# Indexer scores: two heads taken together, the low-part product of each in its own half of the array's rows

**Trace summary.** The page is one execution under the profiler, slowest core; times in us unless marked ns, Lnnn a source line. Parts: engine busy times, 40 slices in busy tenths (PEclk is TensorE's granted clock), DMA queues, the critical chain, the costliest instruction groups (busy, mean ns, idle before and its releaser), DMA issues. The chain is left out here.

```text
span 3869.5 us, 83373 instructions
## 1 busy us (share of the span) xinstructions
PE 3581.7 (93%) x32524; PEld 3092.2 (80%) x32524; DVE 2298.8 (59%) x5832; ACT 2063.5 (53%) x4636; POOL 773.2 (20%) x657
## 2 busy tenths in 40 slices
PE   5999999989899989979788999987999999999899
PEld 4777899978777778867566897976788888888787
DVE  6100110057799983320599999968677777777422
ACT  5222211146788872212586667554677777777411
POOL 3222100011566650002004425315100000000000
PEclk9999999989999999989899999988999999999999
DMA  5332321197433414453413363346644443342332
GB/s 192 112 119 108 126 65 65 46 204 175 100 68 78 111 47 140 139 181 126 100 33 123 123 169 131 110 160 209 149 100 100 89 100 85 82 100 59 137 124 81
DMA packets 336558, 441.65 MB, mean 114 GB/s; under 512 B 18344, under 2 KB 255528, under 8 KB 326824
## 3 DMA queue, kind: packets, MB, share of 16 engines
q1 hardware_dynamic: 271416, 343.72, 33.3%
q10 hardware_dynamic: 64768, 92.81, 6.5%
HBM read 272.37 MB, written 164.10 MB: 113 GB/s over the span
## 5 line engine op out<-in xcount | busy, mean ns | idle before, releaser
L1331 PEld LDWEIGHTS s_o<-s_v,s_pT 128*64 128x64 f32 x13056 | 402.2, 138 | 90.3 <-issue 69.6
L1331 PE MATMUL s_o<-s_v,s_pT 128*64 128x64 f32 x13056 | 437.0, 224 | 20.9 <-issue 20.9
L215 PE MATMUL s_acc<-s_wh,s_hT 128*128 128x256 f32 (+1 forms) x1408 | 428.0, 304 | 6.2 <-ACT s_parts L638 3.1
L216 PE MATMUL s_acc<-s_wl,s_hT 128*128 128x256 f32 (+1 forms) x1408 | 427.6, 304 | 0.0
L217 PE MATMUL s_acc<-s_wh,s_hT 128*128 128x256 f32 (+1 forms) x1408 | 427.2, 303 | 0.0
L1498 ACT ACTIVATE s_probs<-s_probs,s_nmx 128x512 f32<-128x512 f32 (+3 forms) x640 | 416.9, 657 | 11.3 <-DVE s_nmx L1544 11.3
L1316 PE MATMUL s_s<-s_kh,s_qs 128*128 128x512 f32 (+3 forms) x944 | 378.7, 404 | 40.6 <-DMA s_qs<-fm 18.3
L215 PE MATMUL s_acc<-s_hT,s_wh 128*128 128x512 f32 x880 | 351.4, 399 | 54.8 <-DVE s_wl L314 25.7
L1533 DVE CUSTOM_DVE_ANT_0 s_probs<-s_s,s_scores 128x512 f32<-128x512 f32 (+3 forms) x640 | 371.5, 607 | 7.7 <-PEq L91 7.2
L2304 DVE TENSOR_SCALAR_CACHE_REDUCE s_scratch<-s_scores,s_thr 128x384 uint8<-128x384 f32 (+4 forms) x320 | 365.3, 1209 | 1.1
L216 PE MATMUL s_acc<-s_hT,s_wh 128*128 128x512 f32 x880 | 348.2, 396 | 0.0
(11 more groups left out here) (254 smaller groups left out, 7757.8 us busy)
## 6 DMA issues: line engine op xcount, KB each, us to landing
fm<-s_parts ACTq DMA_DIRECT2D x120, 512.0 KB, 2.8
s_qs<-fm SPq DMA_DIRECT2D x58, 512.0 KB, 6.5
s_y<-y SPq DMA_DIRECT2D x32, 640.0 KB, 5.8
y<-s_g SPq DMA_DIRECT2D x18, 1024.0 KB, 5.4
kc<-s_parts SPq DMA_DIRECT2D x32, 512.0 KB, 3.8
s_kh<-kc SPq DMA_DIRECT2D x30, 512.0 KB, 10.3
s_kl<-kc SPq DMA_DIRECT2D x30, 512.0 KB, 12.3
s_w<-in_o_fm SPq DMA_DIRECT2D x25, 512.0 KB, 4.6
```

The lines of the kernel that those rows point to most:

```text
L215: nc.tensor.matmul(out, sh, mh, start=(j == 0), stop=False)
L216: nc.tensor.matmul(out, sh, ml, start=False, stop=False)
L1331: last = nc.tensor.matmul(o_ps[r:r + HD, 0:HD], pT[:, x * P + r:x * P + r + HD], v[:, g.u.kbs[g.a + x], vc:vc + HD], start=(g.first and x ...
```

**Old kernel.**

- device time, median of 3 runs: 3863.45 us (3850.46 to 3867.71)
- profiled execution's span: 3869.5 us
- TensorE (PE) busy, whole span: 3581.7 us (93%)
- VectorE (DVE) busy, whole span: 2298.8 us (59%)
- ScalarE (ACT) busy, whole span: 2063.5 us (53%)
- scoring stage: first load issued, first and last clip started: 1856.20, 1865.0, 2032.9 us
- scoring stage: VectorE's multiply-adds (L2231), first and last started: 1893.3, 2036.1 us

**Task.**

```python
def dsa_sparse_attention(q, c_kv, w_uk, w_uv, q_idx, k_idx, w_idx):
    ...
        isc = jax.nn.relu(jnp.einsum('bqhd,bsd->bqhs', qib, k_idx).astype(jnp.float32))
        isc = jnp.einsum('bqh,bqhs->bqs', wib.astype(jnp.float32), isc) * idx_scale
        isc = jnp.where(admissible[None], isc, -jnp.inf)
        top_val, top_idx = lax.top_k(isc, top_k)
    ...
```

**Modification.** Two heads are now taken together, unit by unit. A second pair of query tiles holds the odd head with its halves swapped (low part above, high part below). The product with the high keys stays one of 128 rows per head. The product with the low keys uses only the high part of the queries: 64 rows, the upper ones for the even head and the lower ones for the odd, and the two are issued one after the other into different PSUM tiles. The product of low queries with low keys is no longer computed. The loads of a pair of heads are four instead of two, the weights' two parts come in separate loads (the low part into clip buffers 2 and 3), and VectorE adds the odd head's unit right after the even head's, into the same scores.

```diff
@@ -2135,17 +2135,21 @@
 def index_scores(nc, c, fm, scores):
 
     pieces = [(b, a, m) for b in range(2, NT) for a, m in chunks(b + 1, PB)]
-    per_head = len(pieces)
-    units = [(h, b, a, m) for h in range(I_HEADS) for b, a, m in pieces]
+    pairs = [(hp, b, a, m) for hp in range(I_HEADS // 2) for b, a, m in pieces]
+    per_pair = len(pieces)
+    units = [(2 * hp + x, b, a, m) for hp, b, a, m in pairs for x in range(2)]
     EARLY = 6 * P
-    first_late = [(b + 1) * P > EARLY for _, b, _, _ in units].index(True)
+    first_late = [(b + 1) * P > EARLY for _, b, _, _ in pairs].index(True)
     with Scope(nc) as sc:
-        qs = [sc.sb(f"qs{k}", [P, S], F32R) for k in range(2)]
+
+        qs = [[sc.sb(f"qs{k}{x}", [P, S], F32R) for x in range(2)] for k in range(2)]
         kh = sc.sb("kh", [P, S], F32R)
         kl = sc.sb("kl", [P, S], F32R)
-        w_rows = sc.sb("w_rows", [I_HEADS, 2, S])
+        w_rows = sc.sb("w_rows", [I_HEADS, S])
         w = sc.sb("w", [P, NT, I_HEADS])
-        pos = [sc.sb(f"pos{k}", [P, PIECE]) for k in range(4)]
+        clips = sc.sb("clips", [P, 4, PIECE])
+        pos = [clips[:, k, :] for k in range(4)]
+        w_low = clips[0:I_HEADS, 2:4, :].rearrange("h a t -> h (a t)")
         s_ps = [sc.ps(f"s{k}", [P, PIECE]) for k in range(4)]
         loaded = sc.sems("loaded", 2)
         early_in = sc.sem("early_in")
@@ -2160,10 +2164,12 @@
         with nc.Block() as block:
             @block.sync
             def _(sp):
-                def load_queries(h, x0, x1, arrived):
-                    for n, rows in enumerate(head_rows(fm, 0, h // 2, h % 2, FM1["qi"])):
-                        sp.dma_start(qs[h % 2][n * HD:(n + 1) * HD, x0:x1].bitcast(F32), rows[:, x0:x1]
-                                     ).then_inc(arrived, 16)
+                def load_queries(hp, x0, x1, arrived):
+                    for x in range(2):
+                        for n, rows in enumerate(head_rows(fm, 0, hp, x, FM1["qi"])):
+                            half = n ^ x
+                            sp.dma_start(qs[hp % 2][x][half * HD:(half + 1) * HD, x0:x1].bitcast(F32), rows[:, x0:x1]
+                                         ).then_inc(arrived, 16)
 
                 def load_keys(x0, x1, arrived):
                     for r in range(2):
@@ -2173,40 +2179,51 @@
 
                 load_keys(0, EARLY, early_in)
                 load_queries(0, 0, EARLY, early_in)
-                sp.dma_start(w_rows[:], fm[:, FM1["ki"] * P + HD:FM1["ki"] * P + HD + I_HEADS, :].rearrange(
-                    "n h t -> h n t")).then_inc(w_in, 16)
+                w_row = FM1["ki"] * P + HD
+                for n, t in enumerate((w_rows[:], w_low)):
+                    sp.dma_start(t, fm[n, w_row:w_row + I_HEADS, :]).then_inc(w_in, 16)
                 load_keys(EARLY, S, keys_in)
                 load_queries(0, EARLY, S, keys_in)
-                for h in range(1, I_HEADS):
-                    if h >= 2:
-                        sp.wait_ge(scored, (h - 1) * per_head)
-                    load_queries(h, 0, S, loaded[h % 2])
+                for hp in range(1, I_HEADS // 2):
+                    if hp >= 2:
+                        sp.wait_ge(scored, (hp - 1) * per_pair)
+                    load_queries(hp, 0, S, loaded[hp % 2])
 
             @block.tensor
             def _(pe):
-                pe.wait_ge(early_in, 96)
-                for ui, (h, b, a, m) in enumerate(units):
-                    if h and ui % per_head == 0:
-                        pe.wait_ge(loaded[h % 2], (h - 1) // 2 * 32 + 32)
-                    if ui == first_late:
-                        pe.wait_ge(keys_in, 96)
-                    if ui == 3:
+                pe.wait_ge(early_in, 128)
+                for n, (hp, b, a, m) in enumerate(pairs):
+                    if hp and n % per_pair == 0:
+                        pe.wait_ge(loaded[hp % 2], (hp - 1) // 2 * 64 + 64)
+                    if n == first_late:
+                        pe.wait_ge(keys_in, 128)
+                    if n == 1:
                         pe.wait_ge(w_sum, 1)
                         for t in range(NT):
                             last = nc.tensor.transpose(s_ps[3][:, t * I_HEADS:(t + 1) * I_HEADS],
-                                                       w_rows[:, 0, t * P:(t + 1) * P], c.ident[0:I_HEADS, 0:I_HEADS])
+                                                       w_rows[:, t * P:(t + 1) * P], c.ident[0:I_HEADS, 0:I_HEADS])
                         last.then_inc(w_turned, 1)
                         pe.wait_ge(w_made, 1)
-                    if ui >= 4:
-                        pe.wait_ge(clipped, ui - 3)
-                    for x, wd in chunks(m * P, BANK):
-                        last = score_group(nc, s_ps[ui % 4][:, x:x + wd], qs[h % 2], kh, kl, b, a * P + x, wd)
+                    for x in range(2):
+                        if n >= 2:
+                            pe.wait_ge(clipped, 2 * n + x - 3)
+                        for k, wd in chunks(m * P, BANK):
+                            nc.tensor.matmul(s_ps[(2 * n + x) % 4][:, k:k + wd], qs[hp % 2][x][:, b * P:(b + 1) * P],
+                                             kh[:, a * P + k:a * P + k + wd], start=True, stop=False)
+                    for k, wd in chunks(m * P, BANK):
+                        for x in range(2):
+                            rows = slice(x * HD, (x + 1) * HD)
+                            last = nc.tensor.matmul(s_ps[(2 * n + x) % 4][:, k:k + wd],
+                                                    qs[hp % 2][x][rows, b * P:(b + 1) * P],
+                                                    kl[rows, a * P + k:a * P + k + wd], start=False, stop=True)
                     last.then_inc(scored, 1)
 
             @block.scalar
             def _(act):
                 for ui, (h, b, a, m) in enumerate(units):
-                    act.wait_ge(scored, ui + 1)
+                    act.wait_ge(scored, ui // 2 + 1)
+                    if ui == 2:
+                        act.wait_ge(w_sum, 1)
                     if ui >= 4:
                         act.wait_ge(added, ui - 3)
                     nc.scalar.activation(pos[ui % 4][:, 0:m * P], s_ps[ui % 4][:, 0:m * P], ACT.Relu
@@ -2214,8 +2231,8 @@
 
             @block.vector
             def _(dve):
-                dve.wait_ge(w_in, 16)
-                nc.vector.tensor_tensor(w_rows[:, 0, :], w_rows[:, 0, :], w_rows[:, 1, :], ALU.add
+                dve.wait_ge(w_in, 32)
+                nc.vector.tensor_tensor(w_rows[:], w_rows[:], w_low, ALU.add
                                         ).then_inc(w_sum, 1)
                 dve.wait_ge(w_turned, 1)
                 nc.vector.tensor_scalar(w[:], s_ps[3][:, 0:NT * I_HEADS].rearrange("p (t n) -> p t n", t=NT),
@@ -2227,7 +2244,7 @@
                     if h == 0:
                         nc.vector.tensor_scalar(dst, src, w[:, b, h:h + 1], None, ALU.mult).then_inc(added, 1)
                     else:
-                        dve.wait_ge(added, ui - per_head + 1)
+                        dve.wait_ge(added, ui if h % 2 else ui - 2 * per_pair + 2)
                         nc.vector.scalar_tensor_tensor(out=dst, in0=src, scalar=w[:, b, h:h + 1], in1=dst,
                                                        op0=ALU.mult, op1=ALU.add).then_inc(added, 1)
 
```

**Outcome.** Run time went up by 0.55%.

The changed kernel takes 3885.85 us (median of 5 runs, 3875.42 to 3889.73) against 3861.87 us for the kernel before over its 5 runs: ratio 1.0055, 95% interval 1.004 to 1.007, about 24 us slower. The profiled execution's span is 3887.9 us.

What follows compares the result with a forecast made beforehand. The prediction took VectorE to pace the scoring stage, so saved TensorE work gains nothing. Dependent waits of 9 us less 1 us in the first pair gave 8 us slower, less 1 us slack: 3870 us, range 3858 to 3883.

Steps and rivals of the forecast that it cites:

- the forecast's sum: Scoring stage: 9 us lost in the last three pairs of heads, 1 us gained in the first, less 1 us slack.
- general slack: Whole change: 1 us taken off the net loss of 8 us.
- the price of that wait: VectorE, odd heads' multiply-adds: about 0.14 us per dependent unit, 9 us in the last three pairs, 3 us in the first.
- TensorE's supply: Scoring stage: TensorE's time stays below VectorE's even if the low-part products do not overlap, so it adds nothing.
- a falling clock: Rival: a less busy TensorE loses clock and paces the stage, about 3920 us; 0.14 for any slowdown over 0.5%.
- The opening: First pair of heads: 9 us saved by interleaving, less 5 us for load bytes and 3 us of waits: about 1 us gained.

**Why the prediction was wrong.**

**What paced the stage was read rightly.** The forecast said that VectorE paces the scoring stage and that taking work from TensorE removes nothing from the path. Before the change VectorE was busy without a pause for 144.15 us, 154 multiply-adds. Putting the saved rows back cost nothing: with all products over 128 rows again the changed kernel's stage took 197.6 us against 202.8. The half-row products of two heads do run side by side (at full clock four of 512 columns take from 2041.56 to 2042.12 us, 0.56 us, where four full ones take 0.90), and the kernel became slower by 24 us (3885.85 against 3861.87, ratio 1.0055, 1.004 to 1.007). The direction was right, and for the forecast's reason; the size was not: 3870 us was forecast, with a range up to 3883. In the stage the forecast's sum is 7 us of loss and the trace shows 21.6; the three steps below make 13.6 us of the difference, and the 1 us taken off as general slack, for which no row spoke, the rest.

**The main cause is the new order of the heads on VectorE, the engine that sets the pace: 13.3 of the stage's 21.6 us in the last six heads alone.** Each odd head's multiply-add now follows directly on the even head's into the same scores and waits for its end. The kernel before with this wait alone, and nothing else changed, took 3880.69 us against 3860.02 (1.0048, 1.0031 to 1.0065).

**The step that failed first is the price of that wait.** The forecast took 0.04 us of gap from tiny 14-element instructions and 0.10 us of lost overlap, 0.14 us in all. With the wait alone each of 88 units cost 0.19 us: in the changed kernel the gap between long instructions is 0.10 us, and 0.08 to 0.10 us of overlap is lost as well. In the last three pairs of heads of the changed kernel it is 13.3 us (17.9 less the 4.6 us of waits for ScalarE), 0.20 us for each of 66 units, instead of the forecast 9. The lost overlap was sized rightly; the gap was read from instructions too small to show it. The Trainium skill, page "VectorE: DVE Perf Modes", section "The DRAIN you can't avoid", tells that eight copies took as long with a semaphore after each as with one at the end. This case's trace does not agree for back-to-back multiply-adds: six of them took 5.26 us without and 6.23 us with the wait. The same section says that a read after a write on this engine needs the semaphore or one instruction in between; the kernel with the odd unit moved one place back keeps the semaphore and has one instruction in between, and its dependent gaps are gone.

**The second step that failed is TensorE's supply, which stood at nothing in the sum: 4.6 us.** The forecast had a falling clock only as a rival, in which TensorE would pace the stage, and left out that two heads' units are now handed over together. At a granted clock of 1.00 TensorE gave a pair of 1024-column units in 1.46 us and VectorE took 2.58 us for them; at 0.50 TensorE needed 3.15 us. In the last six heads the mean granted clock fell from 0.99 to 0.82, with stretches at 0.50, the 1.2 GHz level, mostly behind stretches in which TensorE was busy only 3.8 to 4.6 us of 6 while it waited for free buffers; there VectorE waited for clips, 4.6 us in all. The rival's price, some 50 us, was too high. With the low product back at 128 rows the kernel took 3877.58 us against 3860.02, the clock was 0.95 and those waits were 0.4 us.

**The two hide each other.** With the dependent wait taken out and the half rows kept, the kernel still took 3881.75 us: VectorE's waits for ScalarE rose from 4.6 to 13.5 us. With full rows and no dependent wait it took 3871.84 us against 3860.02, and with each head's unit also finished and signalled by itself, instead of two together, 3862.33 us against 3858.50 (1.0013, 1.0000 to 1.0025). So the loss is three limits one behind the other: the wait on the predecessor, the hand-over in pairs (10 us once the wait was gone and the rows were full), and the half-row products with their clock. Taking out the dependent wait alone gained nothing and putting the full rows back alone 5.2 us of the stage; the hand-over by itself was not run. What makes the clock fall (pauses, half-filled rows, or both) stays open: it also dipped to 0.73 over 6 us with full rows, and with half rows in the old order, TensorE busy 50.00 of 50 us, it stayed at 0.50 from 1850 to 2250 us.

**The opening was called a gain and is a loss.** The forecast had it at 1 us less, extra load bytes and dependent waits set against better interleaving. The first score came 3.2 us later: the head weights, loaded behind the four query loads of a pair instead of two, could be added 12.4 instead of 9.9 us after the first load, and turning them took the rest. The first two heads then took 44.4 instead of 43.9 us: 3.7 us more in all. The terms as measured, 13.3 + 4.6 + 3.7 = 21.6 us, are the stage's 202.8 - 181.2 us.

**What to carry to other kernels.**

Before work is taken from an engine that doesn't set the pace, ask what the new order does to the one that does: here the saved products were worth nothing and one more wait per pair of instructions cost about 0.2 us each. Keep at least one independent instruction between a write and its read on the pacing engine, and price a wait from instructions as long as the ones at stake, lost overlap included. And when a wait is mended, look for the limit behind it before counting the gain: two or three that overlap in time each look cheap or each look costly, depending on which is taken out first.

**What the runs showed of the hardware.**

- A VectorE instruction of 1024 columns overlaps its successor by 0.08 to 0.10 us when nothing holds it, and is followed by a gap of 0.10 us when the successor waits for it. Tiny instructions showed 0.04 us.
- Half-row products in different halves of the array's rows and into different PSUM tiles run at the same time: four of 512 columns in 0.56 us, where four over all rows took 0.90.
- The Trainium skill, page "TensorEngine Tiling (Array Packing)", section "Key Properties", says that changing the tiling mode drains TensorE. The runs agree: with a 64-row product after every 128-row one, 512 columns took 0.72 instead of 0.43 us at the 1.2 GHz level, each weight load starting only with its own product.
- In that kernel TensorE was busy 50.00 of 50 us and was still granted 0.50, from 1850 to 2250 us. So a TensorE that looks fully busy in the profile can stay at the low clock; that and the weight loads that were no longer hidden made the whole kernel 243 us longer.
